# Decode keys of a paged cache: turned in 32 by 32 blocks by VectorE in their own place, and scored by products of 32 rows

**Profile.** How to read it: one execution, slowest core, us unless ns; L and a number is a source line. 1 busy time by engine, 2 the same in 40 slices (tenths; PEclk the granted TensorE clock), 3 DMA queues, 4 the chain that set the end, 5 groups by cost and what they waited for, 6 DMA issues and landing times.

```text
span 2126.2 us, 43287 instructions
## 1 busy us (share of the span) xinstructions
PE 2084.5 (98%) x16771; PEld 2029.1 (95%) x16771; DVE 1572.4 (74%) x2435; ACT 1030.3 (48%) x1959; POOL 308.0 (14%) x489
## 2 busy tenths in 40 slices
PE   9999999998999999999999999999999999999999
PEld 7999998777999989999999999999999999999999
DVE  6766654555433798888888888899878788888876
ACT  6333324555422455555555555565455454554554
POOL 2410002544111321211111111110000000000000
PEclk9999999999999999999999999999999999999999
DMA  5333235883223154546464646495554555554563
GB/s 168 97 82 90 82 102 193 273 265 92 79 81 88 50 147 128 165 124 168 122 167 123 171 121 169 122 283 156 146 146 137 149 143 145 138 144 136 167 170 107
DMA packets 436568, 299.59 MB, mean 141 GB/s; under 512 B 17587, under 2 KB 407445, under 8 KB 436421
## 3 DMA queue, kind: packets, MB, share of 16 engines
q1 hardware_dynamic: 423284, 265.41, 44.5%
q0 software_dynamic: 13088, 32.26, 4.6%
q10 hardware_dynamic: 48, 0.02, 0.0%
HBM read 259.16 MB, written 38.47 MB: 140 GB/s over the span
## 4 chain that ended last, share of the span: by engine, by line
PE 80%; DVE 7%; DMA 5%; issue 3%; ACT 3%; SPq 2%; POOL 0%; ACTq 0%; DVEq 0%
PE ps L2426 10%; PE ps L2429 10%; PE ps L2428 10%; PE ps L2488 7%; PE ps L2087 7%; PE ps L2088 7%; PE ps L2091 7%; PE ps L2490 7%; PE ps L2489 7%; DMA d_raw<-u_rows 5%; DVE w_lo L1901 1%; PE ps L2266 1%; DVE s_sum L1925 1%; DVE d_fac L1894 1%; PE ps L2292 1%
## 5 line engine op out<-in xcount | busy, mean ns | idle before, releaser
L2488 PE MATMUL ps<-d_fac,w_hi 128*128 128x272 f32 x1792 | 524.3, 293 | 10.6 <-DVE w_lo L1901 6.9
L2490 PE MATMUL ps<-d_fac,w_lo 128*128 128x272 f32 x1792 | 519.1, 290 | 0.0
L2489 PE MATMUL ps<-d_fac,w_hi 128*128 128x272 f32 x1792 | 517.5, 289 | 0.0
L2488 PEld LDWEIGHTS ps<-d_fac,w_hi 128*128 128x128 f32 x1792 | 338.1, 189 | 16.8 <-issue 12.9
L2087 PE MATMUL ps<-act_lo,w_hi 128*128 128x272 f32 x1280 | 351.1, 292 | 1.9 <-DVE act_lo L1651 1.9
L2088 PE MATMUL ps<-act_hi,w_hi 128*128 128x272 f32 x1280 | 346.1, 289 | 0.0
L2489 PEld LDWEIGHTS ps<-d_fac,w_hi 128*128 128x128 f32 x1792 | 338.6, 189 | 0.0
L2490 PEld LDWEIGHTS ps<-d_fac,w_lo 128*128 128x128 f32 x1792 | 338.0, 189 | 0.0
L2091 PE MATMUL ps<-act_hi,w_lo 128*128 128x272 f32 x1280 | 265.9, 289 | 0.0
L2087 PEld LDWEIGHTS ps<-act_lo,w_hi 128*128 128x128 f32 x1280 | 241.7, 189 | 5.3 <-issue 3.8
L2088 PEld LDWEIGHTS ps<-act_hi,w_hi 128*128 128x128 f32 x1280 | 241.8, 189 | 0.0
(11 more groups left out here) (295 smaller groups left out, 4416.3 us busy)
## 6 DMA issues: line engine op xcount, KB each, us to landing
w_raw<-in_w_up SPq DMA_DIRECT2D x128, 512.0 KB, 6.3
w_raw<-in_w_down SPq DMA_DIRECT2D x100, 512.0 KB, 4.9
w_raw<-in_w_qkv SPq DMA_DIRECT2D x48, 512.0 KB, 3.8
u_rows<-t_buf POOLq DMA_DIRECT2D x128, 136.0 KB, 2.1
d_raw<-u_rows SPq DMA_DIRECT2D x31, 544.0 KB, 4.1
w_raw<-in_w_o SPq DMA_DIRECT2D x32, 512.0 KB, 4.0
v_page<-in_cache_v SPq DMA_DIRECT2D x64, 256.0 KB, 5.2
d_raw<-u_rows SPq DMA_DIRECT2D x31, 408.0 KB, 5.7
```

Of the source, the lines that this page charges most:

```text
L2488: pe.matmul(out, wh[:, c % 4], lo, start=start and c == 0, stop=False, skip_group_check=not start)
L2489: pe.matmul(out, wh[:, c % 4], hi, start=False, stop=False, skip_group_check=not start)
L2490: ins = pe.matmul(out, wl[:, c % 4], hi, start=False, stop=c == UC - 1, skip_group_check=not start)
```

**Old kernel.**

| | before |
|---|---|
| time, median of 3 (lowest to highest) | 2129.78 us (2128.39 to 2130.41) |
| profiled execution: time / span | 2127.78 us / 2126.2 us |
| TensorE products busy | 2084.5 us (98%) |
| VectorE busy | 1572.4 us (74%) |
| ScalarE busy | 1030.3 us (48%) |
| GpSimd busy | 308.0 us (14%) |
| DMA, mean over the span | 141 GB/s |

**Task.**

```python
def fox_attention(q, k, v, c_q, c_k, q_offset, q_block):
    # logit[t,s] = q_t.k_s/sqrt(HD) + c[t] - c[s] for s <= t
...
        s = jnp.einsum('btkgd,bskd->bkgts', qi, k, preferred_element_type=F32) * scale
        logits = s + (cqi[..., :, None] - ck[..., None, :])
        q_pos = start + jnp.arange(q_block)
        causal = k_pos[None, :] <= q_pos[:, None]
        p = jax.nn.softmax(jnp.where(causal, logits, -jnp.inf), axis=-1)
        return jnp.einsum('bkgts,bskd->btkgd', p.astype(v.dtype), v)
```

**Modification.**

- `turn_page` moves from TensorE to VectorE: each page, 128 tokens by 512, is transposed in 32 by 32 blocks, in place. TensorE's page transpositions and both engines' copies to `kcT` are gone.
- K pages have two whole sets of eight (`k_even`, `k_odd`) for even and odd sequences; `k_odd` lies over part of the weight buffer, so the first two units of the output projection's weights are loaded after the last sequence is scored.
- `score_seq` makes 64 products for each sequence, each with 32 contracted rows, 16 columns of queries and 256 keys, over four banks. The queries for them are stored once to DRAM and read back by four broadcast transfers (`q_rows`).
- `s_logits` reads the scores one slot later, in four pieces.
- The head sums of squares are made in two pieces of 272 columns, before in pieces of 512 and 32.
- The PSUM banks are dealt out anew, and waits are changed to match.

```diff
-        kcT, _, o = at("kcT", [P, 2, NKV, 4 * P], F32, o)
+        k_even, _, o = at("k_even", [P, NPG, KVC], F32, o)
         sprob, _, o = at("sprob", [P, PAST + NS], F32, o)
-        k_low, _, o = at("k_low", [P, 4, KVC], F32, o)
+        q_rows, _, o = at("q_rows", [P, DB, NB, NKV, RQ], F32, o)
...
-        k_high, _, o = at("k_high", [P, 4, KVC], F32, vT_at)
-        assert o <= vT_at + 4 * NKV * T
+        k_odd, _, o = at("k_odd", [P, NPG, KVC], F32, vT_at)
+        assert vT_at + 4 * NKV * T == w_raw_at and o <= w_raw_at + 4 * 2 * UC * P
...
-        SCORE_BANK, PAGE_BANK, PT_BANK, OUT_BANK, SEQ_BANK = 0, 2, 4, 5, 6
+        SCORE_BANK, SEQ_BANK, PT_BANK, OUT_BANK = 0, 2, 6, 7
+        KV_BANK, SEQ_COLS = 6, NPG * R
+        TURN_BANK, SV_BANK, NEW_BANK = SEQ_BANK, SEQ_BANK + 2, SEQ_BANK + 3
+        seq_part = ps[:, SEQ_BANK:SEQ_BANK + DB, 0:SEQ_COLS]
...
-            for u in range(U_O, U_O + 2):
-                k = u - U_O
-                load_unit(u // 4, u % 4, cols(w_o_v, k % 2, (k // 2) * P))
-
 
             def load_k_page(b, p, reg):
 
                 if b:
                     sp.wait_ge(k_turned, (b - 1) * NPG + p + 1)
-                sp.dma_start(k_slot(p), kp[bass.ds(reg, 1)].rearrange("o p f -> p (o f)")
+                if b == 1:
+                    sp.wait_ge(kv_turned, 5)
+                if b >= 2:
+                    sp.wait_ge(seq_scored, b - 1)
+                sp.dma_start(k_pages(b)[:, p, :], kp[bass.ds(reg, 1)].rearrange("o p f -> p (o f)")
                              ).then_inc(page_loaded[p], 16)
 
             def load_v_page(b, p, reg):
@@ -576,8 +583,12 @@
                 if p == 4:
                     load_c_row(1)
                     load_c_row(2)
-                    sp.wait_ge(kv_turned, 5)
                 load_k_page(0, p, ahead[p])
+            sp.wait_ge(q_stored, Q_STORED)
+            for j in range(DB):
+                sp.dma_start(q_rows[:, j].rearrange("p b g r -> p (b g r)"),
+                             q_store[j * R:(j + 1) * R, :].unsqueeze(0).to_broadcast([P // R, R, NB * NH * DS])
+                             ).then_inc(q_loaded, 16)
...
+                    if b == NB - 1:
+                        sp.wait_ge(seq_scored, NB)
+                        for k in range(2):
+                            load_unit((U_O + k) // 4, (U_O + k) % 4, cols(w_o_v, k, 0))
...
+            nc.gpsimd.tensor_copy(q_all.rearrange("p (b n i) -> p b n i", b=NB, i=DS),
+                                  kq[:, NKV:NKV + NH, SEQ:T].rearrange("p n (b i) -> p b n i", i=DS)
+                                  ).then_inc(q_packed, 1)
+            pool.wait_ge(q_packed, 1)
+            pool.dma_start(q_store, q_all).then_inc(q_stored, 16)
...
-            def take_kT(n):
-
-                b, p = n // NPG, n % NPG
-                act.wait_ge(k_turned, n + 1)
-                if p % 4 == 0 and b:
-                    act.wait_ge(half_scored, 2 * b + p // 4 - 1)
-                nc.scalar.copy(kcT[:, p // 4, :, (p % 4) * P:(p % 4 + 1) * P],
-                               ps[:, PAGE_BANK, :].rearrange("p (g n) -> p g n", g=NKV)).then_inc(kcT_act, 1)
...
+            def turn_page(n):
 
                 b, p = n // NPG, n % NPG
-                dve.wait_ge(k_turned, n + 1)
-                if p % 4 == 1 and b:
-                    dve.wait_ge(half_scored, 2 * b + p // 4 - 1)
-                nc.vector.tensor_copy(kcT[:, p // 4, :, (p % 4) * P:(p % 4 + 1) * P],
-                                      ps[:, PAGE_BANK + 1, :].rearrange("p (g n) -> p g n", g=NKV)).then_inc(kcT_dve, 1)
+                dve.wait_ge(page_loaded[p], 16 * (b + 1))
+                nc.vector.transpose(out=k_pages(b)[:, p, :], in_=k_pages(b)[:, p, :]).then_inc(k_turned, 1)
...
-                dve.wait_ge(half_scored, 2 * b + 2)
-                nc.vector.scalar_tensor_tensor(out=sprob[:, 0:PAST], in0=psf[:, SEQ_BANK * 512:SEQ_BANK * 512 + PAST],
-                                               scalar=SCALE, in1=c_dec[:, k], op0=ALU.mult, op1=ALU.subtract
-                                               ).then_inc(s_logit, 1)
+                dve.wait_ge(seq_scored, b + 1)
+                logits_of = sprob[:, 0:PAST].rearrange("p (n i r) -> p i n r", i=DB, r=R)
+                gates_of = c_dec[:, k].rearrange("p (n i r) -> p i n r", i=DB, r=R)
+                for i in range(DB):
+                    ins = nc.vector.scalar_tensor_tensor(out=logits_of[:, i],
+                                                         in0=seq_part[:, i].rearrange("p (n r) -> p n r", r=R),
+                                                         scalar=SCALE, in1=gates_of[:, i],
+                                                         op0=ALU.mult, op1=ALU.subtract)
+                ins.then_inc(s_logit, 1)
...
                 for n in pages_of(u):
-                    if n % 2:
-                        take_kT(n)
-                for b in seq_at(u, 0):
+                    turn_page(n)
+                for b in seq_at(u, 1):
                     s_logits(b)
-                for b in seq_at(u, 1):
...
-                for c0, c1 in ((0, SEQ), (SEQ, T)):
-                    out = psf[:, 2048 + c0:2048 + c1]
-                    pe.matmul(out, ones_r[:], sq_lo[:, c0:c1], start=True, stop=False)
-                    ins = pe.matmul(out, ones_r[:], sq_hi[:, c0:c1], start=False, stop=True)
+                for a in range(2):
+                    cols, out = slice(a * HALF, (a + 1) * HALF), acc(2)[:, a, :]
+                    pe.matmul(out, ones_r[:], sq_lo[:, cols], start=True, stop=False)
+                    ins = pe.matmul(out, ones_r[:], sq_hi[:, cols], start=False, stop=True)
...
-            def turn_page(n):
-
-                b, p = n // NPG, n % NPG
-                if n == 0:
-                    pe.wait_ge(acc_free[1], T_O // 2)
-                if n >= 2:
-                    pe.wait_ge(kcT_dve if n % 2 else kcT_act, n // 2)
-                pe.wait_ge(page_loaded[p], 16 * (b + 1))
-                for g in range(NKV):
-                    ins = pe.transpose(ps[:, PAGE_BANK + n % 2, g * P:(g + 1) * P], k_slot(p)[:, g * P:(g + 1) * P], ident[:])
-                ins.then_inc(k_turned, 1)
-
             def score_seq(b):
-                k = b % 2
-                pe.wait_ge(kcT_act, NPG // 2 * (b + 1))
-                pe.wait_ge(kcT_dve, NPG // 2 * (b + 1))
-                pe.wait_ge(q_packed, b + 1)
+
+                pe.wait_ge(k_turned, NPG * (b + 1))
                 if b:
                     pe.wait_ge(s_out, b)
                 else:
-                    pe.wait_ge(kv_act, 5)
-                    pe.wait_ge(kv_dve, 5)
-                for half in range(2):
-                    for g in range(NKV):
-                        ins = pe.matmul(ps[g * R:(g + 1) * R, SEQ_BANK + half, :], q_pack[:, k, g, :], kcT[:, half, g, :],
-                                        start=True, stop=True)
-                    ins.then_inc(half_scored, 1)
+                    pe.wait_ge(acc_free[1], T_O // 2)
+                    pe.wait_ge(seq_zeroed, SEQ_ZEROED)
+                    pe.wait_ge(q_loaded, Q_LOADED)
+                for j in range(DB):
+                    for i in range(P // R):
+                        rows = slice(i * R, (i + 1) * R)
+                        for g in range(NKV):
+                            cols = slice((g * DB + j) * R, (g * DB + j + 1) * R)
+                            ins = pe.matmul(ps[g * R:g * R + RQ, SEQ_BANK + i, 0:SEQ_COLS], q_rows[rows, j, b, g, :],
+                                            k_pages(b)[rows, :, cols], start=j == 0, stop=j == DB - 1)
+                ins.then_inc(seq_scored, 1)
```

More of the change, by code:

```diff
@@ L39, in fox_layer @@
     RQ = GRP * DS
+    DB = HD // R
     NU = NH * QT
@@ L201, in fox_layer @@
         late_v = row0[:].rearrange("p (t d) -> p t d", d=P)
+        q_all = tmp_c[:, 0, 0:NB * NH * DS]
         lf_page, _, _ = at("lf_page", [P, NB * NPG, NH], F32, kq_at + 4 * T * (NKV + NH - 4))
@@ L207, in fox_layer @@
         c_rows = nc.dram_tensor("c_rows", [NH, SEQ], F32).ap()
+        q_store = nc.dram_tensor("q_store", [P, NB * NH * DS], F32).ap()
         u_rows = nc.dram_tensor("u_rows", [DFF // P // 2, P, 7, HALF], F32).ap()
         c_cache = nc.dram_tensor("c_cache", [NB, NH, NPG, PAGE], F32).ap()
-        SCORE_BANK, PAGE_BANK, PT_BANK, OUT_BANK, SEQ_BANK = 0, 2, 4, 5, 6
+        SCORE_BANK, SEQ_BANK, PT_BANK, OUT_BANK = 0, 2, 6, 7
+        KV_BANK, SEQ_COLS = 6, NPG * R
+        TURN_BANK, SV_BANK, NEW_BANK = SEQ_BANK, SEQ_BANK + 2, SEQ_BANK + 3
+        seq_part = ps[:, SEQ_BANK:SEQ_BANK + DB, 0:SEQ_COLS]
         KEY_TILES = [(0,), (1, 0), (2, 0, 1), (0, 1, 2, 3)]
@@ L241, in kv_move @@
         def kv_move(n):
-            src = ps[:, SEQ_BANK + n % 2, :]
+            src = ps[:, KV_BANK + n % 2, :]
             if n == 4:
@@ L327, in fox_layer @@
         k_turned = sem("k_turned")
-        kcT_act = sem("kcT_act")
-        kcT_dve = sem("kcT_dve")
```

(45 more changed lines are left out.)

**Effect.** New time over old: 1.0095, so slower.

| | before | changed |
|---|---|---|
| median | 2129.69 us (4 runs) | 2148.08 us (4 runs, 2143.66 to 2157.95) |
| ratio, 95% interval | | 1.0095 (1.0077 to 1.0112), slower |
| profiled execution: time / span | 2127.78 / 2126.2 us | 2157.95 / 2156.3 us |
| TensorE products busy | 2084.5 us | 2084.2 us |
| VectorE busy | 1572.4 us | 1591.8 us |

The kernel became 0.95% slower. The profiled execution is the longest of its four runs; where its excess is larger than the median's 18.4 us, the median counts.

What follows compares the result with a forecast made beforehand. TensorE was taken to set the pace in the slots with decode work. 2129.8 us, less 22 us saved on TensorE, plus 9 us for DMA limits and VectorE's bursts, gave 2117 us, range 2106 to 2131 us.

Steps and rivals of the forecast that it cites:

- the 22 us of saved work: TensorE in the attention stage: 53 us of work taken off, about 31 us of new scores added, so about 22 us saved.
- the 9 us taken off for losses: Attention stage: 9 us of the saving given up for busy DMA engines and for VectorE's logits and maximum in one slot.
- TensorE sets the pace: In slots with decode work TensorE, busy 19.08 us of 20, was taken as the limit; VectorE had 9.57, ScalarE 11.41.
- 53 us of page transpositions and old scores: Work leaving TensorE: 19.0 + 18.5 us of page transpositions and 15.4 us of scores, 53 us in all.
- 31 us of new scores: 1024 new score records on TensorE at 30 ns each, the value products' rate, if different row groups run at once.
- Logits and maximum in one slot: VectorE's logits in four pieces and the maximum fall in one slot and may hold back the scores two slots on.
- the full DMA engines: DMA engines busy 0.81 of the time in mid-stage, 0.90 at its start, limit how far the stage can shrink.
- The start: Start of the attention stage: can't shrink much, as DMA is 0.90 busy and pages are loaded no further ahead.
- the rival named as strongest: New scores run only four at once, cost 61 us against 53 freed, about 2142 us; slower by over 0.2% had 0.16.
- The transpositions took VectorE 44.0 us: 64 page transpositions on VectorE at a copy's 688 ns: 44 us, 23 us more than the copies given up; room for it.
- The head sums in equal pieces: Head sums of squares have the same number of columns, 11.5 us for half of them, and should cost the same.
- the 13 us that the forecast had gained: Whole kernel: 22 us of saved work less 9 us taken off, a gain of 13 us.

**Why the prediction was wrong.**

The forecast was 2117 us; the kernel took 2148.08 us, ratio 1.0095 (1.0077 to 1.0112). The main cause of the slowdown is the order on VectorE: it makes a sequence's logits one slot later, with the maximum straight behind. With the logits put back in the slot of the scores, and nothing else changed, the changed kernel took 2134.60 us, 13.5 us less; with the logits made a slot later in the kernel before, and nothing else changed, that kernel took 8.2 us more. The second cause, 6.3 us, is the load of 1 MB of queries' rows that the change adds at the start of the attention stage. In the terms of the forecast, 2129.8 - 22 + 9 us: with both causes taken away the kernel took 2129.69 us, so the 22 us of saved work bought next to nothing, and the 9 us taken off for losses were 18.4 us.

**The step that failed: TensorE sets the pace, so each microsecond taken off it is one off the time.** From that the prediction took 22 us off, 53 us of page transpositions and old scores less 31 us of new scores. It was read from TensorE's 19.08 busy us in 20 in mid-stage. That row showed that TensorE had something at work, not that all of it was on the path. With 19.9 us of page transpositions left out of the kernel before, the time fell by 5.7 us; with 9.0 us of its score products left out, by 8.4 us; with 17.2 us of the new score products left out of the mended kernel (the changed kernel with the logits back in the slot of the scores and the rows loaded from GpSimd's queue), by 15.4 us. An estimate from these three: the change took off 37.5 us at 0.28 and 15.4 us at 0.93, together 25 us, and added 23.4 us at 0.9, 21 us, a net gain of 4 us where the prediction had 22. Measured, with both losses mended, was 2129.69 us, ratio 0.9998 (0.9988 to 1.0008). The factor of 0.28 is in part one of the busy measure itself: with those 19.9 us left out, TensorE's busy time over the whole span fell by 11.1 us only, as groups overlap and others took longer.

**Why the transpositions were cheap.** In part they filled a time in which TensorE would have waited for a prompt unit's softmax. ScalarE copies the transposed probabilities only after an exponential that waits for VectorE. TensorE's wait for that copy was 2.8 us before, 7.6 us with most page transpositions left out, and 23.0 us in the changed kernel. With the copy ahead of the exponential the mended kernel fell from 2129.69 to 2125.30 us, and the same move in the kernel before gave nothing (0.9995, 0.9986 to 1.0004). So it is shown that ScalarE's order costs some microseconds where the transpositions are gone and none where they are there. It is a part of the missing gain: the output copy then waits instead, and the wait for the copy grew by 4.8 us of the 14.2 us that did not come through when transpositions were left out. TensorE's waits for GpSimd, 22.4 us in the changed kernel and 3.3 us before, overlap with those for ScalarE and were not separated from them.

**Logits and maximum in one slot.** The prediction named this and took 9 us off for it and for the full DMA engines together. It was right that the two in one slot cost time, and wrong in the size and the path: 13.5 us for the late read alone, and not because the scores two slots on are held back (TensorE's prompt scores wait for no other engine in the trace). The reads and the maximum last 2.5 us on VectorE, but the prompt's logits, ScalarE's exponential, both ScalarE copies and TensorE stand in a row behind them, eight times.

**The start.** The prediction said that it could not shrink much; it did not look at what the change adds there. The 1 MB of queries' rows is issued ahead of the first value page and the first page of the odd set. With the two small stores behind it, it holds SyncE 7.4 us longer; these pages are issued that much later, and VectorE, which now needs the page in its own order, waited 6.7 us for it. TensorE waited 5.2 us for the rows themselves, which moved at some 100 GB/s while the DMA engines were a quarter busy. So this loss is not one of full DMA engines. Issued from GpSimd's queue and 8 us earlier, the rows cost 6.3 us less; then the DMA engines are 0.91 to 1.10 busy from 336 to 356 us, GpSimd waits 10.9 us for a gate row, and TensorE waited 7.4 us for GpSimd instead. In three other places, once with fewer bytes in front, once in small pieces, once behind two pages, all from SyncE, the kernel took as long or longer (2134.41, 2143.53 and 2137.51 us, against 2134.60 us with only the logits put back). That no order could do better is not shown.

**What was right.** The products on 32 rows do run at once over groups of rows: 25.0 us for 1024 records, where four at once would have been 61 us, so the rival named as strongest, four at once and 2142 us, did not happen; that the time came out near it is chance. The transpositions took VectorE 44.0 us, as forecast, and their load is not a cause: with three quarters left out the mended kernel gained 1.3 us, which can't be told from nothing. The head sums in equal pieces gave about 0.1%, ratio 0.9988 (0.9977 to 0.9998).

**What stays open.** The granted clock fell to 0.77 to 0.91 in several stretches in which TensorE had waited. How much of the 13.5 and 6.3 us is the waits and how much the slower products behind them was not separated. With 21.6 us of transpositions added whose results nobody reads, the clock over the span was 0.990 to 0.993 (0.986 to 0.991 without) and the time rose by 8.8 us, so here the clock was not worth the filling. Of the 13 us that the forecast had gained, the runs account for a part only: work that was not on the path, ScalarE's order, and what is still lost at the start.

**What to carry to other kernels.**

In a software pipeline woven from several engines' programs, a busy share of 95% (19.08 of 20 us here) does not say what an instruction is worth: leave a group out, in the kernel as it is, and measure, before moving it. Work moved onto an engine that has room by its busy time still stands in that engine's order; look at which short instruction of the main loop will be behind it, and whether an unrelated copy stands behind that. Before adding a transfer at the head of a stage, look at the DMA share there, at how long the issuing engine is held, and at the rate at which that one transfer moves. The best version found keeps the change, reads the logits in the slot of the scores, loads the rows from GpSimd's queue and copies ahead of the exponential: 2125.30 us, 0.9973 (0.9962 to 0.9983) of the kernel before.

**What the runs showed of the hardware.**

- Float32 products of 32 rows by 16 columns by 256 came out at 24 ns for a record when 16 of them lay on different groups of rows and columns, against the 60 ns estimated from four column groups at once (15.4 us for 128 records of 512 columns before the change); the records themselves last 378 to 450 ns in the mean, so a group's mean says nothing about its rate.
- VectorE's 32 by 32 block transposition of 128 by 512 float32 in place took 0.70 us, as long as a copy of that size from PSUM (0.69 us), and 0.30 us for 128 by 128. The Trainium skill, "Vector Engine (DVE) Microarchitecture Reference", section "The reshape front-end and per-opcode configuration", has one element per cycle and lane for it. The two times differ by 0.40 us for 384 elements, 1.04 ns for each; that this is one cycle, no run here shows.
- Two gate stores of 32 and 2 KB held SyncE's queue for 2.6 us each when it had just issued 1 MB of transfers, and 0.5 and 0.9 us in the kernel before. With the 1 MB on GpSimd's queue and the DMA engines full (share 1.05 to 1.10 from 340 to 348 us), they held it for 0.4 and 4.0 us.
- The four broadcast transfers of 256 KB that SyncE issued for the queries' rows moved at some 100 GB/s with the DMA engines about 0.26 busy (350 to 356 us); the transfers from 360 to 380 us, for the most part pages of 256 KB from the same queue, moved at 332 GB/s together.
